# The reciprocal roots of the remote tokens, spread over the partitions through a scratch in memory

**Trace summary.** One profiled execution on the slowest core, in us unless ns is written; L12 is line 12 of the kernel. 1 busy time (PEld: TensorE's weight loads), 2 busy tenths in 40 slices (PEclk: granted clock), 3 DMA queues, 4 the chain that ended last, 5 costly groups with the idle time before them and its releaser, 6 DMA issues.

```text
span 843.4 us, 13180 instructions; the slowest of 8 cores (837.7 to 843.4 us)
## 1 busy us (share of the span) xinstructions
PE 812.0 (96%) x5054; PEld 732.1 (87%) x5054; DVE 407.1 (48%) x686; ACT 276.4 (33%) x403; POOL 76.0 (9%) x77
## 2 busy tenths in 40 slices
PE   3799999999999999999999999999999999999995
PEld 1499999999998888888888888888999999988994
DVE  2556979967352214212422232322533557578663
ACT  1256767676341103111310130111334332235240
POOL 1025534300000000000000000000100000000011
PEclk9689999999999999999999999999999999999997
DMA  8989867546560003100310030002395433346741
GB/s 246 333 257 293 239 223 223 176 143 207 159 194 3 1 1 100 51 1 1 101 50 1 1 98 28 1 0 75 106 316 170 181 127 94 111 170 222 201 134 53
DMA packets 30445, 107.32 MB, mean 127 GB/s; under 512 B 3612, under 2 KB 3868, under 8 KB 29616
## 3 DMA queue, kind: packets, MB, share of 16 engines
q1 hardware_dynamic: 27072, 91.70, 35.8%
q0 software_dynamic: 3312, 14.78, 4.9%
HBM read 97.15 MB, written 9.32 MB: 126 GB/s over the span
## 4 chain that ended last, share of the span: by engine, by line
PE 88%; DMA 4%; DVE 3%; issue 2%; SPq 1%; ACT 1%; POOLq 0%; DVEq 0%; ACTq 0%; POOL 0%
PE blk L882 37%; PE blk L921 28%; PE blk L898 8%; PE side L997 5%; DMA mod_b<-w_mod 2%; PE side L970 2%; DMA wlo_raw<-w_units 2%; PE side L1037 1%; PE blk L854 1%; SPq L479 1%; PE side L1035 1%; ACT whi L661 1%; PE side L1016 1%; DVE wlo L1219 1%; PE side L1057 1%
## 5 line engine op out<-in xcount | busy, mean ns | idle before, releaser
L882 PE MATMUL blk<-whi,hrem 128*128 128x512 f32 x896 | 283.2, 393 | 0.0
L882 PEld LDWEIGHTS blk<-whi,hrem 128*128 128x128 f32 x896 | 168.4, 188 | 36.2
L1219 DVE TENSOR_TENSOR wlo<-wlo_raw,whi 128x1024 fp32r<-128x1024 f32 x119 | 150.9, 1289 | 86.8 <-ACT whi L661 84.9
L882 PE MATMUL blk<-wlo,hrem 128*128 128x512 f32 x448 | 174.9, 390 | 0.0
L921 PE MATMUL blk<-hown,whi 128*128 128x272 f32 (+1 forms) x848 | 170.0, 296 | 0.0
L661 ACT ACTIVATE whi<-wlo_raw 128x1024 fp32r<-128x1024 f32 x119 | 122.6, 1051 | 80.7 <-DMA wlo_raw<-w_units 80.4
L921 PEld LDWEIGHTS blk<-hown,whi 128*128 128x128 f32 x848 | 136.6, 188 | 0.2
L1315 DVE SCALAR_TENSOR_TENSOR kslot<-blk,ew,kslot 128x256 fp32r<-128x256 f32 x56 | 27.0, 482 | 214.9 <-ACT vslot L712 214.9
L921 PE MATMUL blk<-hown,wlo 128*128 128x272 f32 (+1 forms) x424 | 127.6, 301 | 0.6 <-DVE stage L1310 0.6
L710 ACT ACTIVATE kslot<-blk,ew 128x256 fp32r<-128x256 f32 x56 | 26.6, 474 | 257.6 <-PE blk L882 242.4
L882 PEld LDWEIGHTS blk<-wlo,hrem 128*128 128x128 f32 x448 | 84.3, 188 | 17.0
(11 more groups left out here) (267 smaller groups left out, 1005.6 us busy)
## 6 DMA issues: line engine op xcount, KB each, us to landing
wlo_raw<-w_units SPq DMA_DIRECT2D x119, 512.0 KB, 4.5
hrem_raw<-x_rem SPq DMA_DIRECT2D x14, 512.0 KB, 7.3
mod_a<-w_mod SPq DMA_DIRECT2D x12, 512.0 KB, 14.7
own_d<-stage SPq DMA_DIRECT2D x20, 272.0 KB, 5.4
wlo_end_raw<-w_units SPq DMA_DIRECT2D x9, 512.0 KB, 5.7
run_state<-state POOLq DMA_DIRECT2D x4, 514.0 KB, 5.5
state_d<-run_state POOLq DMA_DIRECT2D x4, 514.0 KB, 4.5
Sh<-state_d POOLq DMA_DIRECT2D x4, 514.0 KB, 4.8
```

What stands on the lines that cost most here:

```text
L882: last = nc.tensor.matmul(b[:, c, :], hrem[l][:, 2 * s.g + c, K, :], w_part(r, n)[:, k * 512:(k + 1) * 512], start=(K == 0 and q == 0), st ...
L1219: nc.vector.tensor_tensor(w_part(1, n), w_raw(n), w_part(0, n).bitcast(F32), ALU.subtract).then_inc(w_split, 1)
```

**Starting point.**

| what | value |
|---|---|
| time, median of 3 | 845.19 us |
| the profiled execution: its time, its slowest core's span | 845.01 us, 843.4 us |
| spans of the eight cores | 837.7 to 843.4 us |
| busy share of the span: TensorE, VectorE, ScalarE, GpSimd | 96%, 48%, 33%, 9% |
| granted TensorE clock, mean of the core | 0.983 |
| longest chain that ended last: TensorE's share | 88% |
| TensorE waiting for `mod_a` loads, for `mod_b` loads | 13.6 us, 3.2 us |
| TensorE waiting for VectorE's `stage` at L1310 | 0.6 us |
| `mod_b` loads (512 KB, 4): first and last issue; issue to landing | 13.9 and 20.3 us; 17.8 to 20.4 us |
| small loads to landing: `cT` (8 KB, SyncE), `m_out` (GpSimd) | 1.7 us, 7.2 us |
| L953 (`spread`) for u >= 2: instructions, busy, mean | 14, 4.2 us, 379 ns |
| L1219 (split of weights): usual, and beside GpSimd's tree (at 123.72 us) | 1.22 us, 2.58 us |

**Task.**

```python
def rmsnorm(x, g):
    y = xf * lax.rsqrt(jnp.mean(xf * xf, axis=-1, keepdims=True) + EPS)
    return (y * g).astype(x.dtype)

h = rmsnorm(x, norm_g) * (1 + scale[:, None]) + shift[:, None]
q, k, v, o, z_a, g_if, u, v_b, z_b, g_a, g_b = split_cols(h @ w_in)
```

**Patch.** For the remote units GpSimd stores the 128 x 2 roots into a scratch `roots_d` and loads them back broadcast to all partitions, with one wait for the store between the two; VectorE scales from that tile in SBUF. Their diagonals and products with ones are gone; units 0 and 1 keep theirs. The roots of each unit get columns of their own in `rcol`. The 16 semaphores of the modulation's loads become 8, so that a product waits for the two blocks of its pair.

```diff
+    roots_d = nc.dram_tensor("roots_d", [REM // 2, P, 2], F32, kind="Internal").ap()
-        rcol = sb(top, "rcol", [P, 4 + 3])
+        rcol = sb(top, "rcol", [P, 3 + 1 + REM])
-        m_loaded = [sem(f"m_loaded{n}") for n in range(MOD_UNITS)]
+        m_loaded = [sem(f"m_loaded{n}") for n in range(MOD_UNITS // 2)]
+        def root_rows(u):
+            return rdiag[:, u % 2, :].rearrange("p (t c) -> p c t", c=2)
-                        sp.dma_start(w_mod_at(m), w_mod[m]).then_inc(m_loaded[m], 16)
+                        sp.dma_start(w_mod_at(m), w_mod[m]).then_inc(m_loaded[m // 2], 16)
                 for u in range(1, NU):
                     tree(u)
                     power(u)
+                    if u >= 2:
+                        pool.wait_ge(pow_done, u + 1)
+                        pool.dma_start(roots_d[u - 2], roots(u)).then_inc(root_stored, 16)
+                        pool.wait_ge(root_stored, 16 * (u - 1))
+                        pool.wait_ge(xhat_done, max(u - 1, 2))
+                        pool.dma_start(rdiag[:, u % 2, :], roots_d[u - 2].rearrange("p c -> (p c)").unsqueeze(0).broadcast_to([P, 2 * P])).then_inc(root_loaded[u % 2], 16)
-                    pe.wait_ge(m_loaded[m], 16)
+                    pe.wait_ge(m_loaded[m // 2], 32)
-                        block_products(s, SCALED_AT[i])
+                        block_products(s, [u for u in SCALED_AT[i] if u < 2])
                 def scale(u):
+                    if u >= 2:
+                        dve.wait_ge(root_loaded[u % 2], 16 * (u // 2))
+                        for c in range(2):
+                            x = h_raw(1, u)[:, c, :, :]
+                            last = nc.vector.tensor_tensor(x, x, root_rows(u)[:, c, :].unsqueeze(1).broadcast_to([P, KT, P]), ALU.mult)
+                        last.then_inc(xhat_done, 1)
+                        return
                     dve.wait_ge(bcast_done, u + 1)
-                        if k == 0:
-                            for u in ROOTS_AT[i]:
-                                diagonal(u)
+                        if k == 0 and 1 in ROOTS_AT[i]:
+                            diagonal(1)
```

More of the change, by code:

```diff
@@ L327, in build @@
             sem(n) for n in ("stage_act", "stage_dve", "rows_full", "rows_copied", "gates_done"))
+        root_stored = sem("root_stored")
+        root_loaded = [sem(f"root_loaded{s}") for s in range(2)]
         spilled = [sem(f"spilled{s}") for s in range(3)]
@@ L385, in roots @@
         def roots(u):
-            at = 2 * (u % 2) if u else 4
+            at = 4 + 2 * (u - 2) if u >= 2 else 3 * u
             return rcol[:, at:at + len(token_tiles(u))]
@@ L1233, in diagonal @@
                     dve.wait_ge(pow_done, u + 1)
-                    if u >= 3:
-                        dve.wait_ge(bcast_done, u - 1)
                     for t, (lo, hi) in enumerate(token_tiles(u)):
@@ L1241, in scale @@
                 def scale(u):
-                    dve.wait_ge(bcast_done, u + 1)
[L1244 to L1249, removed]
+                    if u >= 2:
[5 more added lines that the diff above has]
+                        return
+                    dve.wait_ge(bcast_done, u + 1)
+                    w = P if u else TOK
+                    nc.vector.tensor_tensor(h_raw(1, u), raw_x(u), norm_bank(u)[:, P:P + w].unsqueeze(1).broadcast_to([P, KT, w]),
+                                            ALU.mult).then_inc(xhat_done, 1)
                 def first_squares():
```

**Outcome.** The kernel now needs 9.3% more time.

The changed kernel takes 923.67 us (median of 4 runs, 920.29 to 924.27) against 844.46 us for the kernel before in the same comparison: a ratio of 1.093, 95% interval 1.090 to 1.096. All eight cores became longer, 912.2 to 922.5 us.

A forecast was written before the change was run, and what follows sets the result against it. TensorE was taken to bound the kernel where the change acts: 845.2 - 2.9 (products with ones) + 1.3 (modulation pairs) + 0.4 (scaling beside the tree) = 844.0 us, range 841.6 to 846.8.

The forecast's parts named there:

- the price of the trip: Remote units' roots through memory: store and load in a row take some 5 us, as a small load landed in 1.7 us.
- its place: Roots' store and load lie off the path: roots there at about 116.6 us, used at 126.2 us, leaving 9.6 us.
- TensorE bounds the kernel where the change acts: Projection steps: TensorE goes from one product to the next, so what leaves its stream comes off the time.
- seven products with ones leave its stream, 2.9 us: TensorE in the projection steps: one such product delayed the next by 0.41 us; removing seven saves 2.9 us.
- A slower kernel, about 851 us: Small transfers queue behind 512 KB weight loads, over 15 us; VectorE stops, 1 us lost per unit; slower by over 0.2%: 0.17.
- Waiting for modulation blocks in pairs costs 1.3 us: Last modulation blocks: the second lands about 1.3 us after the first, and all that follows moves by 1.3 us.
- Scaling out of SBUF loses 0.4 us beside GpSimd's tree: One step near 126 us: two scalings beside GpSimd's tree might lose up to 2.4 us; 0.4 us counted.

**Why the prediction was wrong.**

The main cause: the kernel became 79 us slower because the roots went to memory as 128 pieces of 8 bytes that lie side by side in one KB, and this store held up GpSimd, the DMA engines and VectorE in every unit. With the stored pieces put 512 bytes apart, and the broadcast load reading another KB, the kernel took 863.23 us in place of 923.67. That is 60 of the 79 us. That the pieces and not the load's new source count is shown in a second pair: with the trip read by nobody, and one contiguous row stored in place of the 128 pieces, the load still reading what was stored, the time fell from 889.2 to 859.71 us. The other 19 us stay when both transfers are short, and go with the detour itself: GpSimd still waits 4 us for the store in each unit, between two pieces of its other work.

The steps that failed are the price of the trip (some 5 us, measured 20) and its place (off the path, in fact in the round of every unit). Point by point:

- *TensorE bounds the kernel where the change acts, and seven products with ones leave its stream, 2.9 us.* The first half was right of the kernel before (busy 174.4 of 175 us between 75 and 250 us) and ceased to hold: 114.3 of 175 us after. The products are gone from the trace, but no run took them away alone, so the 2.9 us are neither shown nor refuted; they are small beside 68.7 us of standing still.
- *Store and load take some 5 us, as a small load landed in 1.7 us.* This is the term that was mis-sized, by four times: 11.3 and 8.9 us in the median, 20 us in all. The 1.7 us were those of a load of 8 KB by another engine at the very start of the kernel; it was taken for a small store amid traffic. The table of the profile before had a nearer row, `m_out`, which is a store of a few bytes by GpSimd amid traffic and not a load: 7.2 us. Even in a quiet stretch, at about 1 GB/s of other traffic, the store of this form took 6.1 to 7.7 us and the broadcast load 3.8 to 4.9 us, so 10 to 13 us would have been the least. Traffic adds to it: with the weight loads of the steps cut to an eighth the store took 5.4 us, but the load 10.6 and the kernel still 892.66 us.
- *The trip lies off the path, as VectorE needs the roots 9.6 us after they are there.* These 9.6 us are of one unit (6.7 to 12.7 over the seven), and they look at the engine that reads the roots, not at the one that fetches them. GpSimd works in order: power (it takes the roots), store, wait, load, and only then the tree (it adds up the squares) of the next unit. In the kernel before a unit came every 16.3 us from power to power; power, store, issue and tree are 1.6 + 11.4 + 1 + 5 = 19 us, before any wait for other engines. With the diagonals and products put back, and the trip read by nobody, a unit came every 24.2 us and the kernel took 889.2 us: some 46 us, with late trees and with not one wait of VectorE for the trip. The other 33 us are there only where VectorE also waits for the load. In the chain that ended last this wait stands ahead of the next unit's mean square in VectorE's order and so closes a round of 28.3 us; its share by itself is argued from that chain.
- *A slower kernel, about 851 us, if the small transfers queue behind the weight loads, take over 15 us, and VectorE stops at the scaling.* VectorE does stop there, 13.1 us a unit, and the two transfers do take 20 us. But the queue behind the weights was not the main reason, as 60 us went with the weight loads left as they are; GpSimd's stop was not in it; and the price was eleven times too low: the loss was 79/7 = 11 us a unit, not 1.
- *Waiting for modulation blocks in pairs costs 1.3 us.* The projection's first products came 0.8 us later, but the second step started within 0.01 us of where it had, since the granted clock rose from 0.50 to 1.00 about 1 us sooner. That the two cancelled is luck, seen in one execution of each kernel.
- *Scaling out of SBUF loses 0.4 us beside GpSimd's tree.* In the changed kernel the case did not arise: with GpSimd late, no scaling ran beside a tree, and each took 1217 to 1227 ns, as against 1201 to 1220 from PSUM. The mechanism was right all the same. With the store spread out, two pairs of scalings did run beside a tree, and took 2.99 and 4.00 us in place of 2.36, while in the kernel before a pair from PSUM beside a tree (at 126.22 us) took 2.34:

```profile
142.89 4.00 DVE L1258 TENSOR_TENSOR hrem_raw<-hrem_raw,rdiag 128x1024 f32<-128x1024 f32 x2
```

The clock made it worse. TensorE's granted clock was 0.80 between 75 and 250 us, as against 1.00: behind the stop that ended at 92.09 us it was 0.50 (the level of 1.2 GHz) up to 95.9 us, and a pair of products took 0.65 us; from 97 us on it was 1.00 and a pair took 0.41:

```profile
93.31 0.65 PE L934 MATMUL blk<-hown,whi 128*128 128x272 f32 x2
...
96.47 0.41 PE L934 MATMUL blk<-hown,whi 128*128 128x272 f32 x2
```

The same stands behind the stop that ended at 118.38 us. So TensorE's busy time grew by 10.4 us though it had less to do.

**What to carry to other kernels.**

A store of a few bytes from each of 128 partitions into one contiguous KB is not a small transfer: measure it in the form that it has, in a quiet stretch and amid the traffic, before a chain is built on it. When an engine that works in order is made to wait for a transfer, look at what comes behind the wait in that engine's program and not only at the reader of the data. Where a detour repeats, compare its whole round, with every wait, with the time that one repetition has (here 28.3 us against 16.3); slack in front of one reader says nothing of the round.

**What the runs showed of the hardware.**

- 128 pieces of 8 bytes to one KB of memory: 6.1 to 7.7 us in a quiet stretch; the same pieces 512 bytes apart 1.70 us; one KB out of one partition 1.6 us. The Trainium skill, "DMA: Bandwidth & Descriptors", section "Anatomy of one DMA", has a fit of 2.0 us plus the bytes over 436 KB per us; as an estimate by it, 1 KB would take 2.0 us and 128 KB 2.3 us. The plain load of 128 KB (2.25 us) agrees with that; the row of 1 KB and the spread-out pieces come out a little below it, and the store side by side takes three times as long and more.
- Such a store slows what moves beside it. In the records of single packets of the weight queue's 4 KB pieces, between 75 and 250 us, the longest took 2.1 us before and 8.4 us after; 104 of 4,841 took over 2.5 us after, none did before, none with the pieces spread out, and none with a store of one row. By the same page of the Trainium skill, section "Queues, rings and completion order", a transfer's semaphore write lands only after every earlier write of that DMA engine; that would let one slow write hold others' completions, but no run here separates it from other reasons.
- 128 KB from one KB, broadcast to all partitions: 3.8 to 4.9 us in the quiet stretch; a plain load of 128 KB 2.25 us. In the kernel the difference moved the time by less than its interval.
